# Sample attention: GpSimd waits for the first part of the next scores before it begins a pair of gathers

## The chip, the cores and the metric

The kernel runs on one core of a Trainium2 chip. The time is the device time of one execution in microseconds (us), and fewer is better. The engines have these names in the profile: PE is TensorE (matrix products and transposes), PEld its loading of weights, DVE is VectorE, ACT is ScalarE, POOL is GpSimd, SP is SyncE, which here issues transfers only. A semaphore is a counter that one engine raises and another waits on.

## The reference, cut to what matters

The program is one step of a hybrid decoder layer for 512 prompt tokens and 8 sample sequences of 8 new tokens each. It computes a combined projection, a state-space scan, multi-head latent attention, a merge, and a mixture of 32 experts. The change touches only the latent attention of the sample tokens. Each sequence has 4096 past positions, held in a cache of pages that a page table points to:

```python
c_past = cache_kv_latent[l][page_table].reshape(b_s, past_len, KV_LORA)    # 8 x 4096 x 256
kr_past = cache_k_rope[l][page_table].reshape(b_s, past_len, ROPE_DIM)     # 8 x 4096 x 64
...
s = (jnp.einsum('bqhr,bkr->bhqk', q_lat, c)
     + jnp.einsum('bqhp,bkp->bhqk', q_rope, kr)).astype(jnp.float32) * ATTN_SCALE
s = jnp.where(k_pos[None, :] <= q_pos[:, None], s, -jnp.inf)
pr = jax.nn.softmax(s, axis=-1).astype(c.dtype)
return jnp.einsum('bhqk,bkr->bqhr', pr, c)
```

So each past position is read twice: its latent row (256 numbers) and its rotary key (64 numbers) form the key for the scores, and the latent row is also the value.

## The kernel before, in words

The program runs in stages with a barrier of all engines between them. The sample attention (`stage_sample_attention`, from line 626) stands between the prompt attention and the first merge.

The past of the 8 sequences is cut into 32 units of 1024 positions, 4 for each sequence. A unit is fetched by `load_unit` (lines 361 to 368) with two gathers that GpSimd issues, `rows` (the latent rows, line 365, 128 x 8 KB = 1 MB) and `rots` (the rotary keys, line 367, a quarter of that). Both raise the semaphore `unit_in` of the unit's place. There are 9 places (`RING = 9`); unit u lies in place u % 9. Their memory has the names `rows_ahead`, `rows` and `wkv` (the last lent by a weight that is not needed for a while), and `rots_ahead` and `rots`. Units 0 to 2 are fetched already in the stage before, and units 3 to 8 at the start of this one, without a wait. From unit 9 on a gather waits until its place is free.

Two units make a pair, and each of the 16 pairs is worked on in one step: pair n holds units 2n and 2n + 1. The order of the work is written out by hand, for each engine apart.

- PE does, for each n in turn: `turn(n-1)`, which transposes the probabilities of the pair before (line 735); `scores(n)`, 160 small products of keys and queries (line 755), in three parts that raise `scored[0]`, `scored[1]` and `scored[2]`; and `values(n-1)`, the products of the probabilities with the latent rows (line 767, and line 771 for the first half of a sequence), which raises `pv_done`.
- DVE does `turn_keys(n+1, 0)`, the transposes of the first part of the next pair's keys (line 841, four transposes of rows and two of rots for a whole pair); `highest(n)`, the maximum of the scores (line 850) and its scaling (line 854); then `turn_keys(n+1, 1)` and `turn_keys(n+1, 2)`. The transposed keys have one buffer, so `turn_keys(n+1, 0)` waits for `scored[0]` of pair n. Ahead of each unit's transposes DVE waits for both gathers of that unit. The transposes of a pair's second unit stand behind those of its first.
- ACT does the exponential (line 806) and copies the transposed probabilities (line 796).
- SP fetches the queries of the sequences (line 691), and near the end reloads the lent weight (line 701).

GpSimd's loop is this:

```python
if u >= RING:
    pool.wait_ge(pv_done, (u - RING) // 2 + 1)
load_unit(pool, io, sb, u, rows_of(u), rots_of(u), unit_in[u % RING])
```

Write m for (u - 9) // 2. Units 2m + 9 and 2m + 10 are fetched back to back, as soon as `values(m)` has read the places they go to. These are the second unit of pair m + 4 and the first unit of pair m + 5. There are 12 such waits that differ, m = 0 to 11; the last one releases one unit only, unit 31.

Of the kernel before, what the change touches and what calls it, by code (L numbers as in the profile page):

```python
# [360 lines left out]
def load_unit(pool, io, sb, s, rows, rots, landed):  # L361

    b, c = divmod(s, 4)
    at = bass.IndirectOffsetOnAxis(ap=sb.page_rows[:, b, c:c + 1].bitcast(U32), axis=0)
    pool.indirect_dma_start(out=rows.rearrange("p k r -> p (k r)"), out_offset=None,
                            in_=io.cache_c.rearrange("n (s k) r -> (n s) (k r)", k=BLK), in_offset=at).then_inc(landed, 16)
    pool.indirect_dma_start(out=rots.rearrange("p k r -> p (k r)"), out_offset=None,
                            in_=io.cache_r.rearrange("n (s k) r -> (n s) (k r)", k=BLK), in_offset=at).then_inc(landed, 16)
# [257 lines left out]
def stage_sample_attention(nc, io, sb):  # L626
# [4 lines left out]
    RING = 9  # L631
# [4 lines left out]
    with ExitStack() as ctx:  # L636
# [8 lines left out]
        def rows_of(u):  # L645
            s = u % RING
            if s < AHEAD_UNITS:
                return sb.rows_ahead[:, s]
            return lent[:, LENT.index(s)] if s in LENT else rows[:, own.index(s)]

        def rots_of(u):
            s = u % RING
            return sb.rots_ahead[:, s] if s < AHEAD_UNITS else rots[:, s - AHEAD_UNITS]
# [22 lines left out]
        keyed, scored = [sem(f"keyed{i}") for i in range(3)], [sem(f"scored{i}") for i in range(3)]  # L676
# [9 lines left out]
        with nc.Block() as block:  # L686
            @block.sync
            def _(sp):
                def queries(b):
                    for i in range(4):  # L690
                        sp.dma_start(q4[32 * i:32 * (i + 1), b % 2], io.q_rows[b]).then_inc(q_in[b % 2], 16)

                queries(0)
                queries(1)
                for b in range(2, NSEQ):
                    sp.wait_ge(scored[2], 2 * (b - 1))
                    queries(b)
                sp.wait_ge(pv_done, PAIRS - 3)
                w_val = io.wkv.rearrange("(k p) (h d) -> p k h d", p=P, h=HEADS)
                for r in range(2):  # L700
                    sp.dma_start(sb.wkv[:, r].rearrange("p (h d) -> p h d", h=HEADS)[:, :, NOPE:], w_val[:, r, :, NOPE:]).then_inc(val_in, 16)
                sp.wait_ge(val_in, 32)

            @block.gpsimd
            def _(pool):
                for u in range(AHEAD_UNITS, UNITS):
                    if u == AHEAD_UNITS + 2:
                        pool.memset(prob_new[:], 0.0)
                        pool.memset(probT_new[NS:P], 0.0)
                        pool.memset(c_new[NS:P], 0.0)  # L710
                        pool.memset(new_sum[NQ:P], 0.0)
                        pool.memset(neg[NQ:P, :, 0], -MASKED).then_inc(zeroed, 1)
                    if u >= RING:
                        pool.wait_ge(pv_done, (u - RING) // 2 + 1)
                    load_unit(pool, io, sb, u, rows_of(u), rots_of(u), unit_in[u % RING])

            @block.tensor
# [2144 lines left out]
```

## Time and profile before

| | |
|---|---|
| time, median of 3 runs | 2478.57 us |
| lowest and highest of the 3 | 2475.11 and 2480.01 us |
| the profiled execution's own time | 2472.88 us |
| its span, first to last instruction | 2471.1 us |
| PE busy | 2307.7 us, 93% of the span |
| DVE busy | 1846.2 us, 75% |
| ACT busy | 1320.0 us, 53% |
| POOL busy | 475.4 us, 19% |
| mean granted clock of PE | 0.963 of full speed |

The span is the time from the first to the last instruction; the execution's own time is 1.8 us longer. The sample attention lies between 199 and 372 us of the span. Times such as 227.54 below are positions in the span. A releaser, written `<-`, is what ended an idle time; "issue" means that the profile shows nothing that the engine waited for.

### The profile page before, as it was taken

To read this page: it belongs to the slowest core of one execution; us is meant where nothing else is said; L and a number is where in the kernel's file an instruction comes from. 1 tells how busy PE (TensorE), PEld (TensorE's weight loads), DVE (VectorE), ACT (ScalarE), POOL (GpSimd) and SP (SyncE) were. 2 spreads that over 40 slices of the span, in tenths; PEclk is the share of its full clock that TensorE was granted. 3 is DMA by queue.
4 is the path that set the end of the run, shared out by engine and by line. 5 is a ranking of instruction groups with operands and counts; after the bars stand their busy time and mean duration, and the time that the engine had idled before them with its cause. 6 is when DMAs were issued, how large, how long until landed. Compare 5 with 4: busy or idle time off the path is not lost. (4 is left out here: it accounts for less than half of the span.)

```text
span 2471.1 us, 38505 instructions
## 1 busy us (share of the span) xinstructions
PE 2307.7 (93%) x14457; PEld 1865.4 (75%) x14457; DVE 1846.2 (75%) x2276; ACT 1320.0 (53%) x1412; POOL 475.4 (19%) x414
## 2 busy tenths in 40 slices
PE   8898999899699898798979999999999999999997
PEld 4486779899655554798867888888888888888884
DVE  2577774267567777343668999999999999999998
ACT  1352233233245555321336777777777777777775
POOL 0003410000023333000234221222122112212213
PEclk9998998999899999899979999999999999999999
DMA  5106844222144321422749999999999999999995
GB/s 171 66 3 244 285 162 103 58 85 86 58 131 138 111 90 53 111 86 89 236 128 353 395 394 394 384 374 378 384 380 374 391 380 375 377 386 382 376 383 196
DMA packets 248628, 589.82 MB, mean 239 GB/s; under 512 B 28930, under 2 KB 120323, under 8 KB 244035
## 3 DMA queue, kind: packets, MB, share of 16 engines
q1 hardware_dynamic: 230826, 510.26, 56.1%
q0 software_dynamic: 17680, 77.88, 10.3%
q8 instruction: 83, 1.36, 0.2%
q14 instruction: 39, 0.31, 0.0%
HBM read 552.30 MB, written 35.80 MB: 238 GB/s over the span
## 5 line engine op out<-in xcount | busy, mean ns | idle before, releaser
L2644 DVE TENSOR_TENSOR w_lo<-w_raw,w_hi 128x2048 fp32r<-128x2048 f32 x291 | 660.4, 2289 | 58.5 <-ACT w_hi L2594 56.9
L2594 ACT ACTIVATE w_hi<-w_raw 128x2048 fp32r<-128x2048 f32 x288 | 550.4, 1916 | 128.8 <-PE banks L2522 106.5
L2522 PE MATMUL banks<-w_hi,x_hi 128*128 128x512 f32 x1024 | 319.6, 393 | 3.6 <-DVEq L2683 3.3
L2522 PE MATMUL banks<-w_lo,x_hi 128*128 128x512 f32 x1024 | 316.5, 390 | 0.0
L2522 PE MATMUL banks<-w_hi,x_lo 128*128 128x512 f32 x1024 | 315.8, 390 | 0.0
L2644 DVE TENSOR_TENSOR w_lo<-mergedT,w_hi 128x2048 fp32r<-128x2048 f32 x96 | 220.0, 2292 | 37.6 <-ACT w_hi L2594 37.5
L2522 PEld LDWEIGHTS banks<-w_hi,x_lo 128*128 128x128 f32 x1024 | 192.5, 188 | 40.9
L2522 PEld LDWEIGHTS banks<-w_lo,x_hi 128*128 128x128 f32 x1024 | 192.6, 188 | 40.8
L2522 PEld LDWEIGHTS banks<-w_hi,x_hi 128*128 128x128 f32 x1024 | 190.2, 188 | 41.8 <-DVEq L2683 3.7
L2470 POOL DMA_INDIRECT y_sum<-xT,to_row x31 | 51.0, 1645 | 836.1 <-ACT xT L2626 794.9
L2594 ACT ACTIVATE w_hi<-mergedT 128x2048 fp32r<-128x2048 f32 x96 | 183.8, 1915 | 33.2 <-PE banks L2522 30.9
L2522 PE MATMUL banks<-w_hi,h_hi 128*128 128x512 f32 x512 | 159.0, 392 | 1.2 <-DVE h_lo L2648 0.7
L2522 PE MATMUL banks<-w_hi,h_lo 128*128 128x512 f32 x512 | 158.4, 391 | 0.0
L2522 PE MATMUL banks<-w_lo,h_hi 128*128 128x512 f32 x512 | 158.1, 390 | 0.0
L1539 PE MATMUL banks<-wz,xT 128*128 128x512 f32 x256 | 115.8, 605 | 0.9 <-ACT zs L1677 0.9
L2522 PEld LDWEIGHTS banks<-w_hi,h_hi 128*128 128x128 f32 x512 | 96.4, 189 | 22.6 <-issue 1.0
L2522 PEld LDWEIGHTS banks<-w_lo,h_hi 128*128 128x128 f32 x512 | 96.4, 188 | 20.9
L2522 PEld LDWEIGHTS banks<-w_hi,h_lo 128*128 128x128 f32 x512 | 96.4, 188 | 20.1
L1106 PE MATMUL banks_a<-part_hi_a,w_mhi_a 128*128 128x288 f32 x384 | 83.5, 300 | 17.2 <-DVE w_mlo_a L1142 17.2
L1142 DVE TENSOR_TENSOR w_mlo_a<-w_raw_a,w_mhi_a 128x1024 fp32r<-128x1024 f32 x24 | 29.4, 1225 | 86.1 <-ACT w_mhi_a L1116 86.1
L1539 PEld LDWEIGHTS banks<-wz,xT 128*128 128x128 f32 x256 | 48.8, 196 | 58.4 <-issue 58.4
L1464 POOL TENSOR_TENSOR xdt<-xs_t,dt 128x512 f32<-128x512 f32 (+1 forms) x20 | 25.8, 1291 | 340.8 <-ACT xs_t L1659 319.8
(501 smaller groups left out, 4612.0 us busy)
## 6 DMA issues: line engine op xcount, KB each, us to landing
w_raw<-in_exp_w_gu SPq DMA_DIRECT2D x196, 1024.0 KB, 8.9
w_raw<-in_exp_w_down SPq DMA_DIRECT2D x96, 1024.0 KB, 5.9
mergedT<-in_exp_w_gu SPq DMA_DIRECT2D x64, 1024.0 KB, 8.5
mergedT<-in_exp_w_down SPq DMA_DIRECT2D x32, 1024.0 KB, 9.5
w_x<-in_w_in SPq DMA_DIRECT2D x11, 1024.0 KB, 5.3
out<-h SPq DMA_DIRECT2D x20, 512.0 KB, 4.9
wz<-in_w_in SPq DMA_DIRECT2D x4, 2048.0 KB, 11.1
dec<-acs_rows SPq DMA_DIRECT2D x16, 512.0 KB, 3.9
```

What stands on the lines that cost most here:

```text
L1106: mm = pe.matmul(bank_of(u)[:, piece], wp[:, u % NW, k, :], part[:, piece * H2:(piece + 1) * H2], start=(k == 0 and wp is w_hi and n == 0) ...
L1142: dve.tensor_tensor(w_lo[:, u % NW], w_raw[:, u % NR], w_hi[:, u % NW].bitcast(F32), ALU.subtract).then_inc(w_low, 1)
L1464: ins = pool.tensor_tensor(heads(o[0:n, k % 2], n), x, f[:, g * HG:(g + 1) * HG].unsqueeze(2).broadcast_to((n, HG, PD)), ALU.mult)
L1539: mm = pe.matmul(banks[0:n, 7, :], sb.xT[:, q, P * i:P * i + n], wz[:, g % 2, q, :], start=(q == 0), stop=(q == KD - 1))
L2470: pool.indirect_dma_start(out=io.y_sum, out_offset=bass.IndirectOffsetOnAxis(ap=to_row[:, par, :].bitcast(U32), axis=0), in_=y_out, in_off ...
L2522: mm = pe.matmul(banks[:, bank + c, :], x[:, k, :], part[:, s % NHI, j, c * 512:(c + 1) * 512], start=start, stop=last)
L2594: act.activation(w_hi[:, s % NHI], raw(s, par), ACT.Copy).then_inc(hi_ready, 1)
L2644: dve.tensor_tensor(w_lo[:, s % NHI], raw(s, par), w_hi[:, s % NHI].bitcast(F32), ALU.subtract).then_inc(lo_ready, 1)
```

## The change

GpSimd gets one more wait ahead of each gather from unit 9 on. For unit u it now also asks that `scored[0]` has reached (u - 9) // 2 + 3, which is m + 3: the first part of the scores of pair m + 2 is done.

```diff
                     if u >= RING:
                         pool.wait_ge(pv_done, (u - RING) // 2 + 1)
+                        pool.wait_ge(scored[0], (u - RING) // 2 + 3)
                     load_unit(pool, io, sb, u, rows_of(u), rots_of(u), unit_in[u % RING])
```

In PE's order `values(m)` is followed by `turn(m+1)` and then `scores(m+2)`, so the new wait is for something that PE does after what the old wait asks for. No instruction changes its place on any engine. On GpSimd, the first three units that are gathered with a wait stand so in the program (the row of the memory's name, the cache it is read from, and what is waited for):

```order
-L365 DMA rows_ahead<-in_cache_kv_latent,page_rows 128x2048 [waits sample_attention_pv_done]
-L367 DMA rots_ahead<-in_cache_k_rope,page_rows 128x512
-L365 DMA rows_ahead<-in_cache_kv_latent,page_rows 128x2048 [waits sample_attention_pv_done]
-L367 DMA rots_ahead<-in_cache_k_rope,page_rows 128x512
-L365 DMA rows_ahead<-in_cache_kv_latent,page_rows 128x2048 [waits sample_attention_pv_done]
-L367 DMA rots_ahead<-in_cache_k_rope,page_rows 128x512
+L365 DMA rows_ahead<-in_cache_kv_latent,page_rows 128x2048 [waits latents_x_in4,sample_attention_pv_done]
+L367 DMA rots_ahead<-in_cache_k_rope,page_rows 128x512
+L365 DMA rows_ahead<-in_cache_kv_latent,page_rows 128x2048 [waits latents_x_in4,sample_attention_pv_done]
+L367 DMA rots_ahead<-in_cache_k_rope,page_rows 128x512
+L365 DMA rows_ahead<-in_cache_kv_latent,page_rows 128x2048 [waits latents_x_in4,sample_attention_pv_done]
+L367 DMA rots_ahead<-in_cache_k_rope,page_rows 128x512
```

The name `latents_x_in4` is that of an earlier stage for the same semaphore; here it is `scored[0]`. Nothing moved, and each gather of rows has one more wait ahead of it.

## Rows read from the trace of the kernel before

**Rows 1.** The waits of PE, 199 to 227 us: engine line <- releaser, us, times, longest

```profile
PE banks L735 <- ACT prob L806: 2.8, 1, 2.8
```

**Rows 2.** The waits of PE, 227 to 345 us.

```profile
PE banks L755 <- issue: 0.8, 1, 0.8
```

**Rows 3.** The waits of DVE, 227 to 345 us.

```profile
DVE keyT L841 <- PE banks L755: 19.7, 12, 1.8
DVE mx L850 <- PE banks L755: 4.2, 12, 1.5
```

**Rows 4.** Busy time in three stretches of the stage, and the clock.

```profile
core 0: us, PE busy (x) PEld busy (x) DVE busy (x) ACT busy (x) POOL busy (x), PEclk, DMA share, GB/s
199.00:227.00 28.00, 25.06 (x411) 18.41 (x411) 19.63 (x24) 4.05 (x10) 12.44 (x17) 0.76 0.88 318
227.00:342.50 115.50, 114.75 (x2421) 85.56 (x2420) 90.94 (x110) 30.85 (x72) 43.44 (x46) 1.00 0.78 278
```

**Rows 5.** The timeline of one step: start, us, engine, line, tiles [idle <- releaser].

```profile
227.54 0.94 POOL L365 DMA_INDIRECT rows_ahead<-in_cache_kv_latent,page_rows  x1 [12.20 <-PE banks L771]
...
228.22 4.57 PE L755 MATMUL banks<-keyT,q 32*64 32x256 f32 x160
...
230.31 2.37 DVE L841 STREAM_TRANSPOSE keyT<-wkv 128x1024 f32<-128x1024 f32 x2 [1.75 <-PE banks L755]
...
235.36 0.19 ACT L806 ACTIVATION_READ_ACCUMULATOR prob<-banks,neg 128x1 f32 x1
...
236.32 1.09 PE L735 MATMUL banks<-const,prob 128*128 128x128 f32 x8
...
236.67 0.94 POOL L365 DMA_INDIRECT rows_ahead<-in_cache_kv_latent,page_rows  x1 [4.45 <-PE banks L767]
...
239.62 1.25 DVE L841 STREAM_TRANSPOSE keyT<-rows 128x1024 f32<-128x1024 f32 x1 [1.46 <-PE banks L755]
240.41 0.95 POOL L367 DMA_INDIRECT rots<-in_cache_k_rope,page_rows  x1 [0.30 <-issue]
240.78 1.20 DVE L841 STREAM_TRANSPOSE keyT<-rows_ahead 128x1024 f32<-128x1024 f32 x1
```

**Rows 6.** The timeline of DVE, later steps.

```profile
249.24 2.37 DVE L841 STREAM_TRANSPOSE keyT<-rows_ahead 128x1024 f32<-128x1024 f32 x2 [1.83 <-PE banks L755]
...
335.87 2.37 DVE L841 STREAM_TRANSPOSE keyT<-rows_ahead 128x1024 f32<-128x1024 f32 x2 [1.47 <-PE banks L755]
...
345.50 2.37 DVE L841 STREAM_TRANSPOSE keyT<-rows 128x1024 f32<-128x1024 f32 x2 [1.48 <-PE banks L755]
```

**Rows 7.** Two pieces of the timeline at 213 us, GpSimd's gather and DVE's maximum.

```profile
213.07 1.22 DVE L850 TENSOR_REDUCE mx<-banks 128x1 f32<-128x1024 f32 x1 [1.84 <-PE banks L755]
213.14 0.94 POOL L365 DMA_INDIRECT rows<-in_cache_kv_latent,page_rows  x1 [0.30 <-issue]
```

**Rows 8.** The timeline of PE after the last gather.

```profile
352.71 4.57 PE L755 MATMUL banks<-keyT,q 32*64 32x256 f32 x160
```

**Rows 9.** Gathers of rows, 230 to 342 us: duration in ns, then us from issue to landing.

```profile
L365 POOL DMA_INDIRECT rows<-in_cache_kv_latent,page_rows x10: 936/938/942, 239.2 to 332.9; - x10
...
DMA to landing us min/median/max: 5.5/6.1/7.0
```

**Rows 10.** Gathers of rots, 230 to 342 us.

```profile
DMA to landing us min/median/max: 5.1/6.8/8.8
```

**Rows 11.** Gathers of rots in the burst at the stage's start, 199 to 216 us.

```profile
DMA to landing us min/median/max: 7.5/9.8/11.6
```

**Rows 12.** One first unit's rots, issued at 237.9 us.

```profile
L367 POOL DMA_INDIRECT rots_ahead<-in_cache_k_rope,page_rows x1: 948/948/948, 237.9 to 237.9; - x1
...
DMA to landing us min/median/max: 6.8/6.8/6.8
```

**Rows 13.** DMA queues, 227 to 345 us: packets, MB, share of 16 engines.

```profile
q8 instruction: 20, 0.33, 1.1%
```

**Rows 14.** SP's issues of one sequence's queries.

```profile
L691 SPq DMA_DIRECT2D q<-q_rows x4: 303/420/1069, 242.2 to 244.1; - x4
```

## What the change will do, predicted before it was run

> **What bounds the kernel now.** I read the waits of PE in the stage first, then the busy time by stretch, then the timeline of one step, and last the landing times of the gathers.
>
> In the first 28 us of the stage PE's one large wait is 2.8 us for an exponential [rows 1]. From 227 us on, PE has a single wait, of 0.8 us, that nothing in the profile explains [rows 2]. The stretch from 227.0 to 342.5 us says the same: PE is busy for 114.75 of 115.50 us, at the full granted clock, while DVE is busy for 90.94 us [rows 4]. So PE sets the length of the steps. DVE waits too, 12 times for the scores ahead of its transposes and 12 times ahead of its maximum, but never for a gather [rows 3]. The reader is to see there that the gathers are hidden.
>
> The timeline of one step gives the distances [rows 5]. DVE's transposes at 230.31 (pair 3) begin when the first part of the scores of pair 2 is done, since both engines share one buffer of keys. The next ones, at 239.62 (pair 4), answer to pair 3. The steps are 9.31 us (230.31 to 239.62) and 9.62 us (239.62 to 249.24 [rows 6]) by turns; from 230.31 to 335.87 there are 11 of them.
>
> **Where the new wait ends.** The value that GpSimd now asks for with m = 0, `scored[0]` at 3, is the one that DVE asks for ahead of the transposes at 230.31. So DVE's own start of `turn_keys(m+3, 0)` marks, in the trace of before, when the gathers of m will begin. The first begins 2.77 us later (230.31 for 227.54), the next 2.95 us later (239.62 for 236.67) [rows 5]. Since the old wait is for work that PE does earlier in its own order, the new one is always the later, and it isn't idle: 12 waits of GpSimd grow by 2.8 to 3.0 us.
>
> **What is queued behind it.** Behind the waiting instruction on GpSimd stand only the other gathers of this stage. A pair's four issues take 4.7 us (236.67 to 240.41 + 0.95) [rows 5] of a step of at least 9.3 us, so GpSimd is free again before the next wait. Its last issue, now 1.2 us behind the event at 335.87 [rows 6], ends near 338.1 us, and the stage goes on until 372 us. A second wait on one instruction costs GpSimd at most one of its reactions; I take 0.3 us as the upper end and 0 as the lower, and put it in the landing below.
>
> **Who waits for the gathers.** DVE does, and its nearest deadline is the unit 2m + 9, the second unit of pair m + 4. Its transposes begin one step after the event, plus the transposes of the pair's first unit: 240.78 - 230.31 = 10.47 us after the gathers may begin [rows 5]. In the long steps it is 9.62 + 1.17 = 10.79 us. Unit 2m + 10 has a whole step more.
> - The unit's rots are issued 1.24 us after its rows. In steady state they land 5.1 to 8.8 us after issue [rows 10], and the rows, issued first, 5.5 to 7.0 us after [rows 9]. For the first unit of m = 1 it was 6.8 us [rows 12], so 8.0 us after the pair's first issue. The 8.8 us belong to a second unit (the issue at 240.41), which lands 12.5 us after the first issue and has until about 18.9 us.
> - Taken at the nearest row, 1.24 + 6.8 + 0.3 = 8.4 us against 10.47 us leaves 2.1 us. Taken at the largest steady value, 1.24 + 8.8 + 0.3 = 10.3 us, 0.1 us is left.
> - Before the change the same unit had 2.8 to 3.0 us more. That reserve is what the change spends.
>
> I take 8.4 us, because 11 of the 12 batches shift by nearly the same amount, so that a batch keeps its distance from the one ahead of it, and both the bytes and the step stay the same.
>
> **The cover if a unit is late.** DVE idles 0.2 to 0.35 us ahead of a maximum (4.2 us in 12 waits [rows 3]). The exponential's end, at 235.36 + 0.19 = 235.55, stands 0.77 us ahead of PE's next transposes at 236.32 [rows 5], because PE is still busy with the values. So about 1.0 us of lateness is hidden, and more in the steps of the other kind.
>
> **Other transfers.** SP fetches the queries of a sequence at 242.2 us [rows 14] and they are wanted by the scores of pair 6, whose first part is done two steps after 249.24 [rows 6], near 268 us. They will now be issued while a batch flows that began 3 us later. Even 12 us to landing would end at 256 us. Cost 0. The reload of the lent weight comes near the end of the values of pair 12, and is used at 372 us: cost 0.
>
> **What could be won.** If gathers in flight slowed PE or DVE, moving them would move time. The rows say no. The 160 score products took 4.57 us at 228.22, with gathers [rows 5], and 4.57 us at 352.71, after all of them [rows 8]. DVE's two transposes took 2.37 us at 230.31, while GpSimd issued, and 2.37 us at 335.87 after its last issue [rows 5, 6]. The most that is left to win is PE's one gap, 0.75 us.
>
> The Trainium skill, "SBUF — State Buffer", section "Who interferes with whom", says that GpSimd and some VectorE operations exclude each other at a shared port, whichever starts first. The new phase puts all four issues beside transposes and the maximum. The same section says that on this chip a reduction never takes that port, and the trace agrees: the maximum of 1.22 us at 213.07 and the gather of 0.94 us at 213.14 ran over each other [rows 7], and no gather of rows was longer than 0.942 us [rows 9]. If every issue were instead held for the 2.37 us of the transposes it stands beside, the first rots would land at 10.8 us, 0.3 us late and inside the cover.
>
> **The sum.** The profiled execution took 2472.88 us. GpSimd's 12 waits of +2.8 to +3.0 us are hidden, DVE's wait for gathers is 0 with the value taken, the queries 0, the weight 0, PE's gap -0.75 to 0: 2472.1 to 2472.9 us. The median of the runs shown is 2478.57 us, 5.7 us above that execution, so the forecast by the median is 2478.5 us, with -0.1 as the middle of that gap term, rounded. What a measurement of this kernel can tell from no change is about 0.2%, 5 us; the three runs shown span 4.9 us.
>
> **The rivals.**
> 1. The gathers become the bound (slower). Place: DVE's transposes of the second unit of a pair, lines 841. It decides from a landing more than 9.2 us after issue of the rots (10.47 - 1.24). For it: such landings exist in the burst at the stage's start, 7.5 to 11.6 us [rows 11], where six units stood in line. Against it: in steady state the queue is not deep, and 8.8 is the most. Price with 11.6 us: 12.84 - 10.47 = 2.37 us late, less 1.0 us of cover, 1.4 us in six steps; in the six others 12.84 - 10.79 = 2.05, less up to 1.5, so 0.6 us. Together 6 x 1.4 + 6 x 0.6 = 12 us: 2490.5 us.
> 2. The fetches of program code suffer (slower) or gain. In 118 us of this stage 20 packets of code were fetched through the same 16 DMA engines [rows 13], and PE's unexplained gap of 0.75 us may be such a fetch that came late behind gather packets. A new phase could give each of up to 20 such a gap, 15 us: 2493.5 us; a few of them, 3 us, which is no change that can be measured. Against it: today 19 of 20 cost nothing visible.
> 3. Something is won that the rows don't show, for example the 2.8 us wait in the first steps, and PE's gap with it: 3.5 us, 2475 us, still within 0.2%. To pass 5 us, PE's products would have to become shorter, against which the equal 4.57 us speak.
> 4. The change does nothing, since the new wait is already met. PE's order excludes it; it would give 2478.6 us.
>
> **How the numbers follow.** Forecast, hidden wait, with rival 4: 0.84, 2478.5 us, of which next to all is within 0.2%. Rival 1: 0.07. Rival 2 at a measurable size: 0.03. Rival 3: 0.06, mostly within 0.2%. To these I add that a median of few runs can itself stray beyond 5 us. That gives faster 0.05, within 0.2% 0.86, slower 0.09. The range holds the spread of the runs shown (2475.1 to 2480.0) with a margin for rival 1 in part: 2473.5 to 2484.
>
> **What would show it right or wrong.** In the profile after, GpSimd's gathers of rows that end a wait begin within 0.3 us of DVE's transposes of the first part of the keys, with PE line 755 as the releaser. DVE's waits for transposes remain 12 in this stretch with PE line 755 as releaser, and the step stays at 9.31 and 9.62 us. PE's busy time in the stretch stays within 1 us of its length. Landings of the first unit's rots stay below 9.2 us. I am wrong if DVE waits for a gather ahead of line 841, if its maximum waits longer for the keys than before, if the steps lengthen to 10 us, or if the time moves while all of this stands still.

## The result, and the profile after

The changed kernel took 2481.99 us (median of 42 runs, 2476.79 to 2488.13), the kernel before 2477.14 us (42 runs, 2470.79 to 2484.19). The ratio is 1.0018, with a 95% interval of 1.0012 to 1.0023. The change makes the kernel slower by 0.18%, some 4.5 us (the medians are 4.85 us apart), just under the 0.2% within which I had put no change. The time lies in the forecast range, but the forecast was no movement, and there is one. Of the kernels below, the one that waits for the third part and the repeat of the changed kernel each had one run at a low clock (2965.41 us at 0.74, 3719.71 us at 0.58), which their medians include and their ratios leave out.

The waits of PE and of DVE between 227 and 352 us in the changed kernel (who waited, for whom, us in total, times, longest). They answer to [rows 2, 3]; the line numbers of this stage are higher by one.

```profile
PE banks L756 <- issue: 3.9, 4, 1.2
```

```profile
DVE keyT L842 <- PE banks L756: 21.0, 13, 1.8
DVE mx L851 <- PE banks L756: 9.1, 12, 2.0
```

PE's unexplained wait in the score products was one of 0.8 us and is now four, 3.9 us in sum. DVE waits for no gather, as before. Its waits ahead of the maximum grew from 4.2 to 9.1 us. This is an effect: the four long ones, 1.36 to 1.98 us, begin each in a step in which PE had stopped, and most others are 0.23 to 0.26 us.

The gathers did land in time. The rots of the changed kernel, 232 to 345 us, us from issue to landing, which answers to [rows 10]:

```profile
DMA to landing us min/median/max: 5.6/7.2/9.7
```

Where do the four waits lie? The timeline of PE's score products in two of the steps of the changed kernel (start, us, engine, line, count; in brackets the idle time before):

```profile
248.84 3.70 PE L756 MATMUL banks<-keyT,q 32*64 32x256 f32 x126
253.62 1.45 PE L756 MATMUL banks<-keyT,q 32*64 32x256 f32 x34 [1.09 <-issue]
...
298.10 4.11 PE L756 MATMUL banks<-keyT,q 32*64 32x256 f32 x134
302.76 1.10 PE L756 MATMUL banks<-keyT,q 32*64 32x256 f32 x26 [0.55 <-issue]
```

PE stops in the middle of a run of like products, 34 and 26 products ahead of its end. The other two stops are 48 and 71 ahead (at 322.47 and 342.51 us). Such a stop is called so below: idle time of PE of at least 0.15 us inside a run of like products, with nothing that released it. The idle time counts from the modelled end of the product before, 0.37 us long, so that each stop costs some 0.37 us more than it shows.

The DMA queues show what is near. In the changed kernel's answers for 250.5 to 252.4 us and for 300.2 to 301.4 us there is, in each, one packet of q8, the queue whose packets of program code turn out below to be PE's (packets, MB, share of 16 engines):

```profile
q8 instruction: 1, 0.02, 3.6%
...
q8 instruction: 1, 0.02, 5.1%
```

For the stretches behind them, 252.4 to 253.6 and 301.4 to 302.7 us, no packet of q8 is listed; the first has one packet of 8 KB of the other instruction queue, q14. By the packet records of the trace the four stops end 1.46, 1.41, 1.26 and 1.26 us after the end of a code packet; the one stop of the kernel before ends 1.49 us after one. And by the count of PE's records in the trace (everything that PE is given, weight loads and products for the most part), PE resumes in the changed kernel at its records 3777, 5825, 6593 and 7361. Each is a multiple of 256 and 193 more. A code packet is 16 KB (0.33 MB in 20 packets [rows 13]); in the kernel before, 26 packets of q8 and 6636 records, 25.9 times 256, lie between 199 and 372 us. So PE stands at the borders of equal blocks of its program, one packet for each block, and goes on when the next block has come.

What the stops add up to: from PE's first transposes of probabilities to its last wait ahead of the values, this part of the stage took 146.96 us before (215.78 to 362.74) and takes 151.67 us now (217.54 to 369.21), 4.7 us more. The stops give 3.87 + 4 x 0.37 = 5.35 us now against 0.75 + 0.37 = 1.12 us, 4.2 of the 4.7 us. That is the size of the measured 4.5 us. The two profiled executions lie 7.9 us apart (2480.76 and 2472.88 us), so 3.2 us of their difference stand outside this part, within what single runs of one kernel differ by.

### The profile page after: what moved, and what is told of

It reads as the page before. It is cut to its first block and busy times, and to the rows that moved or that the text cites. A ratio compares the mean times of both kernels' runs of the same rounds, so it can differ in the third digit from the quotient of the medians.

```text
span 2478.9 us, 38528 instructions
## 1 busy us (share of the span) xinstructions
PE 2310.2 (93%) x14457; PEld 1862.8 (75%) x14457; DVE 1846.3 (74%) x2276; ACT 1320.1 (53%) x1412; POOL 482.9 (19%) x414
## 3 DMA queue, kind: packets, MB, share of 16 engines
q8 instruction: 83, 1.36, 0.2%
```

## The experiments

In the table and the text "stretch" is that time, from PE's first transposes of probabilities to its last wait ahead of the values. Every kernel was timed beside the kernel before; ratios are to it, with 95% intervals.

My theory after the result: the fetches of PE's code share the 16 DMA engines with the packets of the gathers, and the change moved the packets to where a late fetch hurts. The rivals were GpSimd's issuing as such, gathers that land late, a loss outside the stage, and luck with the place of the code.

**Fewer bytes, the same issues.** In both kernels each gather of latent rows from unit 9 on becomes a second gather of rotary keys into the same place:

```diff
+                    for dst in (rows_of(u).rearrange("p k r -> p (k r)")[:, 0:BLK * ROPE], rots_of(u).rearrange("p k r -> p (k r)")):
+                        pool.indirect_dma_start(out=dst, out_offset=None, in_=io.cache_r.rearrange("n (s k) r -> (n s) (k r)", k=BLK),
+                                                in_offset=at).then_inc(unit_in[u % RING], 16)
-                    load_unit(pool, io, sb, u, rows_of(u), rots_of(u), unit_in[u % RING])
```

> The changed kernel, in which each gather of latent rows from unit 9 on is replaced by a second gather of rotary keys into the same place (a quarter of the bytes); its output is therefore not the reference's. GpSimd issues as many gathers, at the same points. Theory (the fetches of PE's program code come late behind gather packets in the DMA queues, in the new phase more often): with 60% of the bytes gone, PE's unexplained waits in the score products fall from 3.9 us in the changed kernel's profile to 1 us or less, and the time is 4 to 6 us under the changed kernel's 2482 us, near 2477 us. Rival A (it is GpSimd's issuing, or the second semaphore, beside the score products that disturbs PE): the waits stay at 3 to 4 us and the time at 2482 us. Rival B (the loss lies outside this stage): no change of the time, 2482 us.

> The kernel before with the same smaller gathers from unit 9 on (output not the reference's). Theory: equal to the changed kernel with small gathers within 0.1%, since without the traffic the phase is of no account; 0 to 1 us under the kernel before, whose one gap of 0.8 us goes. Rivals A and B: the changed kernel with small gathers stays 4 to 5 us above this one.

Measured: the changed kernel with small gathers 2472.73 us, ratio 0.9993 (0.9984 to 1.0003), stretch 144.88 us; the kernel before with them 2473.19 us, 0.9996 (0.9987 to 1.0005), stretch 145.71 us. Neither has a stop in the whole stretch. The 4.5 us are gone without the bytes, though GpSimd waits and issues as in the changed kernel. That rules out its issuing, and a loss outside the stage. It also sets the floor: against 146.96 us the kernel before can win 1.3 to 2.1 us by moving gathers.

**Another phase.** The wait of the change, on other semaphores:

```diff
-                        pool.wait_ge(scored[0], (u - RING) // 2 + 3)
+                        pool.wait_ge(scored[1], (u - RING) // 2 + 3)     # second part of the scores
+                        pool.wait_ge(p_ready[1], (u - RING) // 2 + 2)    # or: transposes of pair m + 1
+                        pool.wait_ge(scored[2], (u - RING) // 2 + 3)     # or: third part of the scores
```

> GpSimd waits for the second part of the scores of pair m + 2 instead of the first, so its gathers begin some 1.8 us later still, 4.7 us after those of the kernel before. The first unit's rots have then about 10.5 - 1.8 = 8.7 us to land, against 8.0 us needed. Theory (code fetches against the phase of the gather packets): the packets now cover the first half of the next scores wholly, where PE takes its instructions fastest, so the unexplained waits are at least those of the change, 3 to 6 us in sum, and the time 2481 to 2485 us; DVE still waits for no gather. Rival C (the loss comes from gathers that land late): DVE waits for gathers appear, and the time grows to over 2490 us. Rival A (GpSimd's issuing beside the score products): the issuing has now left the scores for the values, so the waits fall to the level before, 2477 us.

> GpSimd waits for the transposes of the probabilities of pair m + 1, which stand between the values and the scores: its gathers begin about 1 us later than in the kernel before, 1.9 us earlier than in the changed one. Theory: the queue is still quiet when the next scores begin, so the unexplained waits are as in the kernel before, 0 to 1.5 us, and the time 2476 to 2479 us. If any second wait on GpSimd costs, apart from the phase (rival A), it is 2482 us as in the changed kernel.

> GpSimd waits for the third and last part of the scores of pair m + 2, so the gathers begin about 2.6 us later than in the changed kernel. The first unit's rots have 10.47 - 2.6 = 7.9 us to land, against 8.0 us needed in the kernel before: here the reserve of the landing is spent. Theory of the landing: DVE waits for gathers ahead of its transposes for the first time, some 0.1 to 2 us a step, of which 1.0 us is hidden. Theory of the code fetches: the packets cover nearly all of the next scores, unexplained waits of 5 to 12 us. Together 2485 to 2500 us by the kernel before at 2475. If DVE waits for no gather even now, the reserve was larger than the prediction's rows said.

Measured: with the wait for the transposes 2471.10 us, ratio 0.9994 (0.9983 to 1.0004), stretch 145.81 us. With the second part of the scores 2485.19 us, 1.0054 (1.0039 to 1.0069), stretch 156.24 us. With the third part 2485.33 us, 1.0038 (1.0024 to 1.0053), stretch 159.25 us. So a second wait on GpSimd costs nothing by itself, and the loss follows the phase. PE's waits with the wait for the second part, 199 to 385 us:

```profile
PE banks L756 <- issue: 7.3, 7, 1.4
...
PE banks L768 <- issue: 1.6, 1, 1.6
```

I had expected 3 to 6 us here; it was 8.9, of which 1.2 us, at 214.69 us, lie ahead of the stretch. DVE waited for no gather, so lateness of gathers is not the cause. With the wait for the third part DVE does wait for gathers (227 to 352 us):

```profile
DVE keyT L842 <- DMA rots<-in_cache_k_rope,page_rows: 2.6, 2, 1.7
DVE keyT L842 <- DMA rots_ahead<-in_cache_k_rope,page_rows: 1.1, 1, 1.1
```

There the reserve of the landing is spent, where the prediction's deadline of 10.47 us puts it.

**Shifted code.** 96 idle instructions in PE's program, where it stands still for an exponential:

```diff
+                    if n == 0:
+                        for _ in range(96):
+                            pe.sem_inc(pad, 1)
                     pe.wait_ge(expd, n + 1)
```

> The changed kernel with 96 idle instructions (increments of an unused semaphore) in PE's program ahead of its first wait for an exponential, where PE stands still for 2.8 us anyway. They shift the rest of PE's code in this stage by 96 instructions, which is 48 products with their weight loads. Until now PE's unexplained waits in the score products ended, in different kernels, at the same few places of the program: 34, 26, 48, 18, 56 or 3 products ahead of the end of the scores. Theory (a wait is PE standing at the border of a block of code whose fetch is late): the places move by 48 products, to 82, 74, 96, 66, 104 or 51 ahead of the end, or drop out of the scores; the time stays 3 to 8 us above the kernel before, since some blocks end in the scores wherever the code lies. Rival (the waits have to do with operands or data at these products): the places stay 34, 26, 48 and 18. The idle instructions themselves cost 0 to 2 us.

> The kernel before with the same 96 idle instructions in PE's program. Theory: the waits are again few, 0 to 2.5 us in sum, wherever the code lies, because the transfers are quiet when the scores begin; time within 2 us of the kernel before, plus 0 to 2 us for the idle instructions. Rival (the kernel before was only lucky with the place of its code, and the change with its own): this kernel has as many waits as the changed one, 3 to 5 us, and the two shifted kernels are equal in time.

Measured: 2497.34 us for the changed kernel, ratio 1.0087 (1.0071 to 1.0103), stretch 155.54 us; 2490.34 us for the kernel before, 1.0062 (1.0044 to 1.0080), stretch 146.71 us. The idle instructions cost far more than I had said: PE's wait of 2.8 us became one of 13.9 us in both. Between themselves the two still compare: with the code shifted the change costs 7.0 us by the medians of 5 and 6 runs. Their intervals overlap a little, and the profiles decide: the stretch is 8.8 us longer, with five stops against one. So the kernel before was not merely lucky with the place of its code. The stops of the changed kernel with shifted code:

```profile
254.22 0.65 PE L760 MATMUL banks<-keyT,q 32*64 32x256 f32 x6 [0.31 <-issue]
274.10 1.11 PE L760 MATMUL banks<-keyT,q 32*64 32x256 f32 x29 [0.84 <-issue]
...
326.02 1.21 PE L760 MATMUL banks<-keyT,q 32*64 32x256 f32 x21 [1.96 <-issue]
```

PE waits 11 us longer ahead of these steps, more than a step, so the times do not pair with those above; the count of records does. With the 96 counted, PE resumes here at records 3521, 4289, 5569, 6337 and 7105, and each is again a multiple of 256 and 193 more. That holds for every stop in the score products and the values of all fourteen traces. The borders stay where the count puts them, and the work moves past them: record 3777, 34 products ahead of the end of pair 4's scores without the shift, stands 85 ahead with it, near the 82 that I had expected. (Where PE does not stop, weight loads start a few products early, and such a count is good to 3 or 4 products.) PE did not stop at those moved borders. It stopped at others that the shift had brought near the end of the scores of other pairs: 6, 29, 21 and 44 products ahead in pairs 3, 5, 10 and 12, and one among the values. The stop ahead of the inserted code, in the first scores, stayed 23 ahead. So a stop belongs to a count of instructions and not to the data.

**The changed kernel again.**

> The changed kernel once more, unaltered, for a second profile and a time on the same chip as the others. Theory: unexplained waits of 2 to 6 us in the score products, at the same places as in its first profile, and 4 to 6 us above the kernel before. If the sum is under 1.5 us while the time is again 4 to 6 us longer, the waits seen in the first profile are not the cause.

Measured: 2481.45 us, ratio 1.0020 (1.0009 to 1.0031), stretch 152.16 us. Its stops in the scores lie at the same places, and a fifth one, of 0.50 us, stands among the values:

```profile
254.63 1.45 PE L756 MATMUL banks<-keyT,q 32*64 32x256 f32 x34 [1.40 <-issue]
304.03 1.10 PE L756 MATMUL banks<-keyT,q 32*64 32x256 f32 x26 [0.83 <-issue]
323.70 1.55 PE L756 MATMUL banks<-keyT,q 32*64 32x256 f32 x48 [1.01 <-issue]
...
343.75 2.38 PE L756 MATMUL banks<-keyT,q 32*64 32x256 f32 x71 [0.67 <-issue]
```

**Other traffic.** With the small gathers in the phase of the kernel before, SP copies the cache into unused memory through its own queue, once or twice a step, beside the scores or behind them:

```diff
+                    sp.wait_ge(p_ready[1], n)            # or: sp.wait_ge(scored[2], n + 1)
+                    sp.dma_start(io.extra[P * n:P * (n + 1)], src[P * n:P * (n + 1)]).then_inc(extra_done, 16)
```

> The kernel before with the small gathers (output not the reference's), and with other traffic in place of the bytes left out: in the steps of pairs 2 to 14 SP copies 1 MB of the cache into unused scratch memory, DRAM to DRAM, through its own hardware queue. The copy is issued when the transposes ahead of scores(n) are done, so its packets lie beside the score products. Theory (any packets on the DMA engines at that time delay the fetches of PE's code): unexplained waits come back at the known places of the program, 34, 56, 26, 48 or 71 products ahead of the end of the scores, 2 to 6 us in sum, and the stretch from the first turn to the last values grows from 145.7 us to 148 to 151 us. Rival (only GpSimd's own packets, or its issuing, matter): 145 to 146 us and no such wait.

> As the kernel with the copies beside the scores, but each copy is issued when scores(n) are done, so that its packets lie beside the values and the next transposes; output not the reference's. Theory: the same bytes by the same queue cost little here, waits of 0 to 1.5 us in sum, stretch 145 to 147 us, and the time is 2 to 5 us under that of the other kernel. If both kernels have the same waits, the phase does not matter for this traffic and the theory of the phase is wrong or incomplete.

Measured: 2472.81 us, ratio 0.9999 (0.9989 to 1.0008), stretch 146.12 us, no stop in the stretch; and 2473.63 us, 1.0002 (0.9993 to 1.0012), stretch 145.48 us, one stop. The expectation for the copies beside the scores failed. The DMA share from 227 to 345 us was 0.66 and 0.72 with them, 0.76 in the kernel before; why this traffic made no stops isn't settled. (The next expectation speaks of 14% of the bytes; the 13 copies of 1 MB were about half of the 27.55 MB moved from 227 to 345 us.) Two copies in packets of 8 KB, like the gathers', came next, with a share of 0.91 and 0.90:

> As the kernel with SP's copies beside the scores (small gathers, output not the reference's), but with two copies of 1 MB in each step instead of one, and with a destination whose rows are not contiguous, so that each row of 8 KB is a packet of its own, as in the real gathers, instead of few packets of 64 KB. The first copies showed no effect; they put as few as 14% of the bytes of the stage into short bursts. If the delay of the code fetches is one of traffic that lasts (any queue), waits at the known places (34, 56, 26, 48, 71 products ahead of the end) appear now, 2 to 6 us in sum, and the stretch from the first turn to the last values is 148 to 151 us. If only packets of GpSimd's own queue delay the code, there are none: 145 to 147 us.

> The same two copies of 8 KB rows, issued when scores(n) are done. Theory of lasting traffic and its phase: fewer waits than with the copies beside the scores, 0 to 2 us in sum, stretch 145 to 148 us. If only GpSimd's queue matters, none in either.

Measured: beside the scores 2475.88 us, ratio 1.0007 (0.9997 to 1.0017), stretch 149.50 us, with two stops in it. Behind the scores 2487.44 us, 1.0050 (1.0036 to 1.0064), stretch 160.07 us. PE's waits with the traffic behind the scores, 199 to 375 us:

```profile
PE banks L769 <- issue: 8.9, 7, 2.2
...
PE banks L781 <- issue: 2.1, 1, 2.1
```

Of these, 2.2 us lie ahead of the stretch. So the stops need no large gathers of GpSimd: with the small ones alone there was no stop, and SP's packets bring them back at the same places. But I had the phase the wrong way round. What is issued behind the scores hurts most.

**What the phase is.** I looked for the explanation first in the busy share of the DMA engines at the start of the scores. In the kernel before, three stretches of 2 us from the start of scores (us, POOL busy, granted clock, DMA share, GB/s):

```profile
237.50:239.50 2.00, 1.39 (x3) 1.00 0.62 119
247.10:249.10 2.00, 1.39 (x3) 1.00 0.57 110
256.40:258.40 2.00, 1.39 (x3) 1.00 0.64 119
```

and in the changed kernel:

```profile
239.30:241.30 2.00, 0.00 (x0) 1.00 0.98 408
248.80:250.80 2.00, 0.00 (x0) 1.00 0.97 310
259.80:261.80 2.00, 0.00 (x0) 1.00 0.39 152
```

The engines are less busy there before, and mostly full after. Here is the mean over 11 steps for each kernel, for the first 2 us of the scores and the 2.5 us behind them. A packet's time is counted where it starts, so that a short stretch can show more than 1.

| kernel | DMA share, first 2 us | next 2.5 us | stretch, us |
|---|---|---|---|
| wait for the transposes | 0.43 | 0.83 | 145.8 |
| before, shifted code | 0.58 | 0.95 | 146.7 |
| before | 0.59 | 0.96 | 147.0 |
| SP's rows beside the scores | 0.87 | 0.95 | 149.5 |
| changed | 0.93 | 0.43 | 151.7 |
| changed, shifted code | 0.75 | 0.42 | 155.5 |
| wait for the second part | 1.02 | 0.79 | 156.2 |
| wait for the third part | 1.02 | 0.94 | 159.3 |
| SP's rows behind the scores | 0.95 | 0.94 | 160.1 |

The three kernels with a quiet start have short stretches whatever follows, and three of the four that are full in both have the longest. The order isn't strict: SP's rows beside the scores are full in both and cost less than the change does. The share tells the tendency and not the stop.

The packet records tell more. Paired in order, each border has one packet of q8, which starts about when PE passes the border before, or later. Here is how long after, in us, at the four borders where the changed kernel stops (a value below 0 is a packet that started before PE's record there):

| block that begins at record | changed, small gathers | before | changed |
|---|---|---|---|
| 3777 | 0.6 | -0.1 | 2.5 |
| 5825 | 0.2 | -0.2 | 2.2 |
| 6593 | -1.4 | 1.7 | 4.3 |
| 7361 | 1.0 | 2.6 | 6.0 |

From 227 to 352 us the packets themselves take 0.9 to 1.4 us in all three kernels, so it is the start that traffic puts off. A stop follows when the packet ends less than about 1.6 us ahead of the border: at the four stops PE resumes 1.26 to 1.46 us after its end, and at all other borders of these steps in the changed kernel but two the packet had ended 2.3 us or more before. The two are records 5057 and 7105, with 1.4 us each and pauses of 0.3 and 0.4 us between products, too short to count as stops. Record 5057 is where the kernel before has its only stop: its packet started 2.2 us after the border there, and 1.4 us in the changed kernel. So the new phase helps one block and hurts four. How much lateness a block can bear follows from where it lies. In the scores PE takes 160 products and as many weight loads in 4.57 us [rows 5], some 70 instructions a us, where the values take 64 in about 3.5 us. In the kernel before, PE takes 3.6 us from the border ahead of record 3777 to that record, and 6.8 us for the block ahead of 7361, which holds values.

So bytes, phase and position in the program each decide, through the time at which a code packet starts. Why the DMA engines start it late, whether behind the gathers' packets in a queue or otherwise, isn't settled: no run here separates that.

## Why the prediction was wrong

- What bounds the stage: right. PE sets the steps, and the loss is PE's.
- Where the new wait ends: the event is right, the reaction isn't. I expected GpSimd's gathers within 0.3 us of DVE's transposes. The timeline of the changed kernel shows 0.75 us:

```profile
232.06 2.37 DVE L842 STREAM_TRANSPOSE keyT<-wkv 128x1024 f32<-128x1024 f32 x2 [1.76 <-PE banks L756]
232.81 0.94 POOL L365 DMA_INDIRECT rows_ahead<-in_cache_kv_latent,page_rows  x1 [16.21 <-PE banks L756]
```

  The gathers moved by 3.5 us against PE and not by 2.8 to 3.0. A second wait costs nothing by itself, as the wait for the transposes shows. Whether 0.5 us less of a shift would have cost less, no run shows.
- Who waits for the gathers: right. DVE waited for none, and waited first where the deadline was passed. The largest landing of rots was 9.7 us instead of 8.8, the largest that the trace gives for a first unit 8.2 us against the limit of 9.2, so the batches did not quite keep their duration.
- Queries and the lent weight, cost 0: right; no wait for them in the stretch.
- "What could be won", and the sum: here it failed. The term "PE's gap -0.75 to 0" had an upper end of 0. I compared 160 products with gathers in flight against 160 without, found 4.57 us in both, and concluded that traffic doesn't slow PE. The equal times are right, and they show that a product does not run slower. But both samples are steps in which no block of code came late: at 228.22 us a border lies 15 products ahead of the end, and its packet had ended 2.4 us before PE came to it. So the comparison could not show the effect. The term was +4.2 us. (The middle of the range that I gave it is -0.4, and -0.1 went into the sum; that is 0.3 us.)
- Rival 2, the fetches of program code, was the mechanism, and the "few of them, 3 us" in it was near. I gave it 0.03 at a size that can be measured, on the ground that 19 of 20 fetches cost nothing. That is a count in the old phase, and the change moves the phase; it says nothing on how many would cost in the new one. The rule that the evidence called for: an unexplained wait that already occurs once, in the very stretch whose transfers are moved, needs a price on both sides.
- Since I took the loss as bounded by the gathers' landing, the chance for slower was thin, 0.09. That the time still fell in the range is no merit of the sum: the range was wide for other reasons, the spread of the runs and rival 1.
- Of the signs that I had named, DVE's maximum waited longer, and steps lengthened to 10.7 to 11.4 us where PE stopped, while the others stayed at 9.3 to 9.6 us but for one of 10.1. Both point at PE, and neither at a gather.

## What to carry to other kernels

A transfer that is hidden can still cost, through what shares the DMA engines with it: a long unrolled program is itself fetched by packets, and PE stops where a block comes late. Look in the trace for waits of PE named "issue" inside a run of like products, and at the queue of code packets just ahead of them; if PE resumes 1.2 to 1.7 us after such a packet, and at counts of its records that differ by multiples of 256, they are this. When a burst of transfers must be placed, try to leave the engines quiet when the densest part of the instruction stream begins; starting a prefetch as early as its buffer allows did that here, and was worth 0.2% against a start 3.5 us later. Adding or removing instructions moves the borders, so measure such a change in more than one place of the code.

## What the runs showed of the hardware that I had not expected

- PE's stops end 1.25 to 1.62 us after the end of a 16 KB code packet, in every kernel, and always at a record that is a multiple of 256 and 193 more.
- The packet for a block starts 0.4 us (median) after PE passes the border before it with small gathers in flight (changed kernel, 18 borders), and up to 6.0 us after with the full ones.
- 96 increments of a semaphore on PE, 0.15 us apart in the trace, took a wait of 2.8 us to 13.9 us.
- GpSimd began a gather 0.75 us after DVE had reacted to the same semaphore.
- SP's copies in packets of 64 KB, 1 MB in a step, cost nothing; two copies in packets of 8 KB cost 3.8 us or 14.4 us in the stretch over small gathers alone (145.7 us), by their phase.
